# Moving one early gate load, the ring slots from the recurrence on, and one job of the first token tile in a hybrid decoder step

## What was changed

The load of the second early gate tile, ("pre", 2, 1), moves from behind the sample pages' loads into the queue's first loop. From the first mz tile to the last the ring slots are swapped: with LOADS numbered in order (mz 0 is load 14, early tile (2, 2) is 16, mz 2 is 17, mz 3 is 18, and `PA0` is 19), the even loads now take slot 1 and the odd ones slot 0. The first half of w_mq, which waits for the last tile in slot 0, thereby waits for the last job of mz 2, and the second half for that of mz 3. In token tile 0 all three jobs are in `fill_G(0, 0)`, ahead of the recurrence's first level, and `fill_G(0, 1)` is empty.

```diff
 MZ0, PA0, PB0, PM0 = LOAD_OF["mz", 0], LOAD_OF["gate", 0, 0], LOAD_OF["gate", 1, 0], LOAD_OF["gate", 2, PM_ORDER[0]]
-SLOT = [(i - max(x for x in (0, MZ0, PA0) if x <= i)) % 2 for i in range(len(LOADS))]
+SLOT = [(i - (PA0 if i >= PA0 else MZ0 - 1 if i >= MZ0 else 0)) % 2 for i in range(len(LOADS))]
...
 def fill_G(r, x):
     jobs = [STAGE["MZ"][sum(FILL_G[:r]) + k] for k in range(FILL_G[r])]
-    return jobs[:len(jobs) - 1] if x == 0 else jobs[len(jobs) - 1:]
+    first = len(jobs) - (r > 0)
+    return jobs[:first] if x == 0 else jobs[first:]
...
             sp.dma_start(pt_sb[:, :], page_table.rearrange("(a b) g -> a (b g)", a=1)).then_inc(pt_in, 16)
-            for i in range(2, LOAD_OF["pre", *EARLY[1]]):
+            for i in range(2, LOAD_OF["gq", 0]):
                 load_slot(i)
...
             sp.dma_start(comb, tab["comb"]).then_inc(comb_in, 16)
-            load_slot(LOAD_OF["pre", *EARLY[1]])
             page_keys(2)
             load_slot(LOAD_OF["gq", 0])
```

## The program it belongs to

```python
h = rmsnorm(x, norm_x)
proj = h @ w_in
(aq, ak, av, az, gq, gk, gv, gz, gr, mq, mz, gl) = jnp.split(proj, ...)
oa = diff_attention(rmsnorm(aq), k_all, v_all, ...)       # paged past for the samples
ua = (rmsnorm(oa, g_oa) * (1 - lam_init) * silu(az)) @ w_branch[0]
ob, S = gla_chunked(gq, gk, gv, log_a, S0, chunk)         # recurrence over chunks of 64
ub = (rmsnorm(ob, g_ob) * silu(gz)) @ w_branch[1]
om = softmax(rmsnorm(mq, g_qm) @ mem_k) @ mem_v           # 256 memory tokens
um = (om * silu(mz)) @ w_branch[2]
merged = sigmoid(g_a) * ua + sigmoid(g_b) * ub + sigmoid(g_m) * um
y = x + merged @ w_o
```

## Baseline

| | before |
|---|---|
| median of 3 executions | 1324.71 us (1321.75 to 1325.03) |
| the profiled execution, its own time | 1324.4 us |
| its span in the profile | 1322.6 us |
| mean granted TensorE clock | 0.987 |
| TensorE matmul busy | 1271.2 us, 96% |
| VectorE, ScalarE, GpSimd busy | 42%, 34%, 10% |
| chain that ended last, TensorE's share | 88% |
| chain that ended last, VectorE, DMA and ScalarE | 5%, 3%, 2% |

### Profiler output for the unedited kernel

One profiled execution on the slowest core, in us unless ns is written; L12 is line 12 of the kernel. 1 busy time (PEld: TensorE's weight loads), 2 busy tenths in 40 slices (PEclk: granted clock), 3 DMA queues, 4 the chain that ended last, 5 costly groups with the idle time before them and its releaser, 6 DMA issues.

```text
span 1322.6 us, 19409 instructions
## 1 busy us (share of the span) xinstructions
PE 1271.2 (96%) x7790; PEld 1108.1 (84%) x7790; DVE 555.0 (42%) x1213; ACT 453.9 (34%) x1023; POOL 129.1 (10%) x222
## 2 busy tenths in 40 slices
PE   6999999999997999999979999999999999999997
PEld 5788889888776886889967788778899999999886
DVE  5663435556872223257754344331223222223511
ACT  5553224545662243346552334221212111112200
POOL 0000000011031000000001000000012222322000
PEclk9999999999998999989979999999999999999999
DMA  7432111111007330101121230333111114210432
GB/s 254 154 119 88 41 48 44 33 33 32 7 12 213 107 100 33 32 17 45 47 97 40 89 103 10 111 120 115 49 48 40 34 49 141 70 49 12 151 101 71
DMA packets 91657, 97.79 MB, mean 74 GB/s; under 512 B 8690, under 2 KB 65970, under 8 KB 91442
## 3 DMA queue, kind: packets, MB, share of 16 engines
q1 hardware_dynamic: 85938, 81.00, 20.0%
q0 software_dynamic: 4336, 13.90, 2.9%
q10 hardware_dynamic: 1296, 1.67, 0.3%
HBM read 80.99 MB, written 15.56 MB: 73 GB/s over the span
## 4 chain that ended last, share of the span: by engine, by line
PE 88%; DVE 5%; DMA 3%; ACT 2%; issue 1%; SPq 0%; POOLq 0%; POOL 0%; DVEq 0%; ACTq 0%
PE heavy L957 14%; PE heavy L958 14%; PE heavy L959 14%; PE heavy L983 7%; PE heavy L985 7%; PE heavy L984 7%; PE heavy L1048 4%; PE scores L1101 3%; PE attended L1126 2%; PE scores L1270 1%; DMA arena<-x_prompt 1%; PE transposed L1115 1%; PE scores L1371 1%; PE transposed L1078 1%; DMA w_o_whole<-w_o 1%
## 5 line engine op out<-in xcount | busy, mean ns | idle before, releaser
L1540 ACT ACTIVATE arena<-heavy 128x364 f32<-128x364 f32 (+1 forms) x108 | 50.9, 471 | 357.6 <-PE heavy L959 354.1
L957 PE MATMUL heavy<-h_hi,rc_hi 128*128 128x364 f32 (+1 forms) x456 | 156.2, 343 | 0.0
L958 PE MATMUL heavy<-h_lo,rc_hi 128*128 128x364 f32 (+1 forms) x456 | 150.5, 330 | 0.0
L959 PE MATMUL heavy<-h_hi,rc_lo 128*128 128x364 f32 (+1 forms) x456 | 150.4, 330 | 0.0
L715 POOL TENSOR_TENSOR merged<-merged,arena 128x364 f32<-128x364 f32 (+1 forms) x48 | 65.3, 1360 | 404.1 <-DVE arena L2022 404.1
L957 PE MATMUL heavy<-h_hi,rp_hi 128*128 128x364 f32 (+1 forms) x312 | 102.6, 329 | 0.0
L958 PE MATMUL heavy<-h_lo,rp_hi 128*128 128x364 f32 (+1 forms) x312 | 102.4, 328 | 0.0
L959 PE MATMUL heavy<-h_hi,rp_lo 128*128 128x364 f32 (+1 forms) x312 | 102.4, 328 | 0.0
L2022 DVE SCALAR_TENSOR_TENSOR arena<-arena,heavy 128x364 f32<-128x364 f32 (+1 forms) x48 | 25.5, 531 | 179.4 <-PE heavy L959 179.4
L957 PEld LDWEIGHTS heavy<-h_hi,rc_hi 128*128 128x128 f32 x456 | 86.8, 190 | 4.9 <-issue 3.9
L958 PEld LDWEIGHTS heavy<-h_lo,rc_hi 128*128 128x128 f32 x456 | 86.6, 190 | 0.0
(11 more groups left out here) (346 smaller groups left out, 2840.3 us busy)
## 6 DMA issues: line engine op xcount, KB each, us to landing
rc_whole<-w_in SPq DMA_DIRECT2D x19, 512.0 KB, 4.0
out<-arena POOLq DMA_DIRECT2D x36, 256.0 KB, 3.3
rp_whole<-w_in SPq DMA_DIRECT2D x13, 512.0 KB, 3.8
arena<-x_prompt SPq DMA_DIRECT2D x8, 512.0 KB, 6.8
arena<-cache_k_a SPq DMA_DIRECT2D x16, 256.0 KB, 3.4
arena<-cache_v_a SPq DMA_DIRECT2D x16, 256.0 KB, 4.1
ra_whole<-w_in SPq DMA_DIRECT2D x8, 512.0 KB, 4.0
arena<-cache_mem_k SPq DMA_DIRECT2D x8, 512.0 KB, 5.2
```

The lines of the kernel that those rows point to most:

```text
L957: nc.tensor.matmul(out, a_hi, b_hi, start=(x == 0), stop=False)
L958: nc.tensor.matmul(out, a_hi, b_lo, start=False, stop=False)
L959: end = nc.tensor.matmul(out, a_lo, b_hi, start=False, stop=(x == len(terms) - 1))
L1540: nc.scalar.activation(tanh[m % 2][:, 0:cw], bank[:, 0:cw], ACT.Tanh, scale=0.5)\
```

## Measured

The edit saved 1.3% of the run time.

The kernel with the change takes 1307.09 us (median of 4 executions, 1302.70 to 1310.26); the kernel before, beside it, 1324.80 us. The ratio is 0.9868, with a 95% interval of 0.9844 to 0.9892: faster by 1.3%.

The account below looks back on a forecast made before the run. TensorE, busy 96% of the span and ending the chain of waits, was taken as the bound, leaving only its idle time and slow clock to win. Terms of 9.5, 5 and 1.5 us made 16 us: 1309 us, range 1303 to 1317.

Parts of the forecast that it names:

- ScalarE's in-order wait for the early load held the sample pages: At L1185: ScalarE's 9.95 us wait for early tile (2,1) leaves TensorE idle 7.63 us; ending it gives 9.5 us.
- the clock's part of it: Behind the wait at L1185: score matmuls and page transposes ran at the lower clock, costing about 2 us more.
- a next wait in its place: Behind the early load's wait: another wait may replace it, as the tail's guess passes through GpSimd; allowed for in the range.
- The first half of w_mq leaves the path, and two of seven microseconds stay: At L1270: the half lands one or two token tiles earlier; of 7.01 us wait some 2 remain, giving 5 us.
- In token tile 0 a covered wait of 2.44 us is traded for short ones, 1.5 us net: Third gate job ahead of the recurrence covers 2.44 us but uncovers 1.31 and 0.57 us; 1.5 us, between 0 and 3.
- The way to the other side: Token tile 0's short waits drop the clock, earlier loads only uncover next waits: near 1329 us; slower by over 0.3% given 2%.

## Looking back

### Why the prediction was right

The forecast was 1309 us, out of three terms: 9.5 us for the early gate load, 5 us for the first half of w_mq, 1.5 us for token tile 0. The measured time was 1307.09 us, 17.7 us below the kernel before. The main cause is the early gate load: put alone into the kernel before, it took the time from 1323.92 to 1313.88 us, by 10.0 us. The ring slots alone took it to 1318.54 us, by 5.4.

- *ScalarE's in-order wait for the early load held the sample pages.* Right. ScalarE stood 9.95 us at the cast of a weight tile that TensorE needed only for a later job, and the eviction of the first sample page, which TensorE needed at once, stood behind that cast. With the load issued some 20 us earlier, TensorE's 7.63 us of idle time are gone. What the forecast did not name is that VectorE stood behind the same cast, 10.47 us at the subtraction of the same tile, and that the copy which released TensorE was VectorE's; the one load ended both waits. The term was put at 9.5 and the stretch fell by 9.94 us; the clock's part of it, put at 2 from slow matmuls behind the wait, was 2.31. The forecast allowed for a next wait in its place, behind the end of attention, which passes through GpSimd; it did not come: TensorE's idle time in that stretch fell from 8.56 to 0.93 us.
- *The first half of w_mq leaves the path, and two of seven microseconds stay.* Right, in mechanism and size: the wait behind token tile 6 fell from 7.01 to 2.08 us, and its stretch by 4.93. With that half held back until the last mz job, and all else of the change in place, the wait was 6.98 us again and the time 1313.26 us. The clock of the stretch stayed at 0.69 either way, so here the gain is idle time alone but for 0.48 us.
- *In token tile 0 a covered wait of 2.44 us is traded for short ones, 1.5 us net.* The sum lies within the term's range of 0 to 3 by luck: the step to it was wrong. The forecast took part of the wait as saved; the measured idle time is the same, 2.44 us before and 2.47 after. What changed is that the matmuls ran at full clock: busy time fell from 19.41 to 16.85 us for the same 140 matmuls, with the granted clock at 1.00 instead of 0.84. The whole 2.54 us by which the stretch fell are the clock's, which the forecast had as a risk here and not as the gain. In the time no gain is shown: with that part alone the kernel took 1322.60 us, a ratio of 0.9996 (0.9986 to 1.0006).
- *The way to the other side*, put at 1329 us without a sum, asked that the short waits in token tile 0 drop the clock and that the two earlier loads only uncover other waits. Neither came: the clock stood at 1.00 there, and each load's part alone shortened its own stretch by 9.87 and 4.92 us.

By the medians the parts alone give 10.0, 5.4 and 1.3 us, 16.7 in all, against 17.7 us for the whole change, which was measured beside other executions of the kernel before. The 1.3 us of token tile 0 are within the noise. A second reading of that part is smaller still: the whole change with w_mq held back, which is the early load and token tile 0 with the slots' gain taken out, took 1313.26 us, 0.6 us less than the early load alone. So what the third part adds to the time stays open.

### What to carry to other kernels

Where engines work in order, a load's deadline is set by the first instruction that waits for it on any engine, and by what stands behind that instruction; here a cast for a later job held up an eviction that was needed at once. So ask of each issue in a queue which wait it stands behind, and whether its buffer was free long before: both loads could go about 20 us earlier without another buffer. And count a stall of TensorE together with the slow matmuls behind it, by the busy time of the same stretch in both traces.

### What the runs showed of the hardware

- An idle gap of 2.44 us in token tile 0 was followed by the lower level of TensorE's clock (1.2 GHz) in all three kernels that had it, but not at the same point. Eight score matmuls right behind it took 1.23 us in the kernel before and 1.22 us with the ring slots alone swapped, against 0.71 us at the full 2.4 GHz. With the early load alone they still took 0.72 us, and only the next eight, behind another gap of 0.76 us, took 1.09. The mean clock of the stretch was 0.84, 0.92 and 0.92 in these kernels, and the same 140 matmuls kept TensorE busy for 19.41, 18.14 and 18.31 us.
- Three gaps of 0.8, 0.8 and 0.9 us within 5 us, the same idle time in sum, left the clock at 1.00 and the busy time of these matmuls at 16.85 us, in all three kernels that had them.
- The Trainium skill, "TensorE: Matmul & The Clock Gate", Part 1, "What's actually happening", says that activity releases a throttle and that the observation does not start anew with the kernel, so that the point of change depends on where the first matmul falls in it. The three kernels above, where the clock fell at different points behind the same gap of 2.44 us, agree with that; no run here shows the mechanism itself.
- The spread of the executions goes with the clock: those of the whole change took 1302.70, 1306.52, 1307.65 and 1310.26 us at mean granted clocks of 0.999, 0.995, 0.994 and 0.991. So a difference of 2 us between single executions of this kernel says nothing: they spread over 7.6 us.
